# Block A of a two-block decoder trunk takes its 128-column samples' segment first instead of last in every stage

### What does this kernel compute?

```python
for l in range(DEPTH):
    mod = (c_act @ w_ada[l] + b_ada[l]).reshape(n, N_MOD, D_MODEL)
    sh1, sc1, g1, sh2, sc2, g2 = (mod[:, i] for i in range(N_MOD))
    h = modulate(rmsnorm(x, norm_g[l, 0]), sh1, sc1)
    if l % 2 == 0:
        y, sa, sb = even_mixer(h, hist_a[e], hist_b[e], ...)
    else:
        y, sv = odd_mixer(h, w_in_c[o], ...)
    x = x + g1[:, None, :] * y
    h = modulate(rmsnorm(x, norm_g[l, 1]), sh2, sc2)
    x = x + g2[:, None, :] * (jnp.square(jax.nn.relu(h @ w_ff1[l])) @ w_ff2[l])

def even_mixer(h, hist_a, hist_b, w_in, conv_a_w, ...):
    a_val, a_gate, b_x, b_b, b_c = jnp.split(h @ w_in, ...)
    a = a_val * jax.nn.sigmoid(a_gate)
    a = causal_dwconv(jnp.concatenate([hist_a, a], axis=1), conv_a_w) + conv_a_b
    a = jax.nn.silu(layernorm(a, ln_a_g, ln_a_b))
    bx = b_c * b_x
    b = b_b * causal_dwconv(jnp.concatenate([hist_b, bx], axis=1), conv_b_w)
    return jnp.concatenate([a, b], axis=-1) @ w_out, ...

def odd_mixer(h, w_in, b_in, ...):
    u, v = jnp.split(jax.nn.gelu(h @ w_in + b_in), 2, axis=-1)
    v = layernorm(v, ln_v_g, ln_v_b)
    s = jnp.einsum('hts,bnshd->bnthd', ws, vc) + b_s
    return (u * s) @ w_out, v[:, -t:]
```

### What was edited?

Block A's list in SEGS becomes (2, 0, 1), which makes it equal to SEGS_A. Two places that meant "the first segment" by writing 0 now name the first of the list: the wait for a weight slot in the even mixer, and the pair of ticks in the odd mixer that make room for the two long VectorE operations on the returned rows. Block B's order is unchanged.

```diff
-SEGS = ((0, 1, 2), (0, 1))
+SEGS = ((2, 0, 1), (0, 1))
 SEGS_A = ((2, 0, 1), (0, 1))
...
                         tile = 3 * j + i
-                        if seg == 0:
+                        if seg == SEGS[b][0]:
                             pe.wait_ge(*wfull("eb", b, l, tile // 4))
...
                               bias=col(C_BU + o_ * 8 + 4 * g + oc))
-                        if oc % 2 and not (g == 0 and seg == 0 and oc < 2):
+                        if oc % 2 and not (g == 0 and seg == SEGS[b][0] and oc < 2):
                             tick()
...
-                        if g == 0 and seg == 0 and oc < 2:
+                        if g == 0 and seg == SEGS[b][0] and oc < 2:
                             rows_returned(b, l, oc)
                         elif oc % 2:
                             tick()
```

### Where does the old version spend its time?

The page is one execution under the profiler, slowest core; times in us unless marked ns, Lnnn a source line. Parts: engine busy times, 40 slices in busy tenths (PEclk is TensorE's granted clock), DMA queues, the critical chain, the costliest instruction groups (busy, mean ns, idle before and its releaser), DMA issues.

```text
span 3098.2 us, 49870 instructions; the slowest of 8 cores (3078.8 to 3098.2 us)
## 1 busy us (share of the span) xinstructions
PE 2931.6 (95%) x17906; PEld 1426.5 (46%) x17906; DVE 1397.7 (45%) x2498; ACT 1029.1 (33%) x1774; POOL 232.2 (7%) x410
## 2 busy tenths in 40 slices
PE   2798999999998999999999999999999899999997
PEld 1344455544444445554444444555444444555443
DVE  1264753343346673334325666333433767333432
ACT  2445450331233451222226445122222445122221
POOL 2100010000010110000001011000000110000000
PEclk7789999999999999999999999999999999999998
DMA  9574557734333357744344355774434343333632
GB/s 197 98 157 92 112 108 128 133 68 81 70 69 74 77 99 127 126 80 82 70 100 99 69 110 105 125 128 81 82 70 80 62 75 69 69 69 69 138 74 82
DMA packets 57607, 294.51 MB, mean 95 GB/s; under 512 B 7572, under 2 KB 20884, under 8 KB 26904
## 3 DMA queue, kind: packets, MB, share of 16 engines
q0 software_dynamic: 38736, 256.89, 45.4%
q1 hardware_dynamic: 18632, 34.42, 4.0%
HBM read 498.34 MB, written 13.24 MB: 165 GB/s over the span
## 4 chain that ended last, share of the span: by engine, by line
PE 84%; DVE 4%; DMA 4%; issue 3%; ACT 2%; POOL 1%; SPq 1%; DVEq 0%; ACTq 0%; POOLq 0%
PE ps L361 78%; DMA ring<-w_d 2%; PE ps L346 2%; PE ps L415 2%; DMA stk<-a 2%; DVE stat L1163 1%; PE ps L378 1%; SPq L1280 1%; ACT h L653 1%; POOL stat L1328 1%; POOL stat L1325 1%; PE ps L510 0%; DVE tmp L890 0%; PE ps L537 0%; DVE tmp L1198 0%
## 5 line engine op out<-in xcount | busy, mean ns | idle before, releaser
L361 PE MATMUL ps<-h,ring 128*128 128x512 bf16 (+1 forms) x7360 | 1423.4, 353 | 53.7 <-DVE tmp L1198 28.7
L361 PEld LDWEIGHTS ps<-h,ring 128*128 128x128 bf16 x7360 | 663.6, 99 | 765.2 <-issue 132.6
L361 PE MATMUL ps<-fbuf,ring 128*128 128x512 bf16 (+1 forms) x5120 | 962.3, 347 | 0.0
L697 ACT ACTIVATE gat<-ps 128x512 f32<-128x512 f32 (+1 forms) x720 | 376.7, 531 | 1027.8 <-PE ps L361 1007.0
L361 PEld LDWEIGHTS ps<-fbuf,ring 128*128 128x128 bf16 x5120 | 459.4, 98 | 483.8
L920 DVE SCALAR_TENSOR_TENSOR x<-ps,mods,x 128x512 f32<-128x512 f32 x384 | 287.3, 751 | 804.9 <-PE ps L361 804.9
L1229 DVE TENSOR_TENSOR fbuf<-gat 128x512 bf16<-128x512 f32 (+1 forms) x640 | 393.7, 626 | 465.7 <-ACT gat L697 458.2
L627 ACT ACTIVATE sq<-x 128x512 bf16<-128x512 f32 (+1 forms) x360 | 199.6, 564 | 605.9 <-DVE x L920 531.8
L1318 POOL DMA_DIRECT2D ring<-w_d x228 | 123.7, 543 | 2573.9 <-PE ps L361 2443.9
L361 PE MATMUL ps<-mo,ring 128*128 128x512 bf16 (+1 forms) x1280 | 256.7, 348 | 8.2 <-ACT mo L685 3.0
L653 ACT ACTIVATE h<-tmp,mods 128x512 bf16<-128x512 f32 x256 | 182.2, 717 | 120.3 <-DVE tmp L890 118.2
(11 more groups left out here) (96 smaller groups left out, 1044.7 us busy)
## 6 DMA issues: line engine op xcount, KB each, us to landing
ring<-w_d POOLq DMA_DIRECT2D x228, 1024.0 KB, 9.2
stk<-a SPq DMA_DIRECT2D x64, 135.0 KB, 11.5
y_d<-x SPq DMA_DIRECT2D x6, 1024.0 KB, 6.1
stk<-a POOLq DMA_DIRECT2D x32, 135.0 KB, 6.8
stk<-a POOLq DMA_DIRECT2D x32, 134.0 KB, 7.7
x<-x_d POOLq DMA_DIRECT2D x2, 2048.0 KB, 26.2
x<-x_d SPq DMA_DIRECT2D x2, 2048.0 KB, 16.5
stk<-a SPq DMA_DIRECT2D x16, 144.0 KB, 8.1
```

The source lines that it names most:

```text
L361: mm = pe.matmul(t[:, 0:n], wt[:, tile * nk + k, :], src[:, k, c0:c0 + n], start=(k == 0), stop=(k == nk - 1))
L697: act.activation(out=t[:, 0:n], in_=bank[:, 0:n], func=func).then_inc(*inc(name, *key))
```

### How long did it take before?

| what | value |
|---|---|
| time, median of 2 runs | 3089.74 us (3089.62 to 3089.85) |
| profiled execution, its own time | 3099.8 us |
| span of its slowest core (3) | 3098.2 us (cores 3078.8 to 3098.2) |
| TensorE (PE) busy | 2931.6 us, 95% |
| VectorE (DVE) busy | 1397.7 us, 45% |
| ScalarE (ACT) busy | 1029.1 us, 33% |
| GpSimd (POOL) busy | 232.2 us, 7% |
| chain that ended last | PE 84%, DVE 4%, DMA 4%, issue 3%, ACT 2% |
| PE's longest waits in total | weights for line 378 53.3 us, VectorE's line 1198 29.3, the DMA stk<-a 18.2, squares of line 627 15.3 |
| stk<-a issued by SyncE, issue to landing | 11.5 us median (64 issues of 135 KB) |

### What was expected?

The prediction took TensorE, busy for 95% of the span, to bound the kernel. Its terms, plus 6, minus 7, plus 2 and plus 1, summed to plus 2 us: 3092 us, with a range of 3080 to 3104.

### Faster or slower?

Run time stayed within half a per cent, up by 0.41%.

The kernel became a little slower. The median over all runs is 3106.36 us after (13 runs) against 3093.46 us before (12 runs). The ratio is 1.0041, 95% interval 1.0031 to 1.0051, which is 12.7 us (9.6 to 15.8) on 3093 us and far within 2%.

A forecast was written before the change was run, and what follows sets the result against it.

The forecast's parts named there:

- the new wait for vnb: Block A's odd mixer: the first gate product reads vnb's last-normed tile, so TensorE waits about 8 us for the samples' rows.
- the time can change only where TensorE waits at the seams of block A's mixers: Whole kernel: the change removes none of TensorE's work and only moves the 128-column segment; no separate size given.
- Odd mixer: plus 6 us forecast: Block A's two odd layers: work left over by the wait for vnb is done later, 2 to 4 us lost in each.
- Even mixer: minus 7 plus 2 us forecast: Block A's even mixers: a 512-column step hides the second slice's bank wait, minus 7; first slice sooner behind transfers, plus 2.
- MLPs: plus 1 us forecast: MLPs: the short segment changes places; evictions lag behind short products while a norm runs beside them, plus 1 us.
- The sentence on the other side: Strongest opposing case: slower clock after the 8 us stand and late stk transfers on every even layer, together 3110 us.

### Why was the prediction wrong?

The prediction said 3092 us, 2 us more than before, in 3080 to 3104. The ratio measured is 1.0041, 12.7 us more than before on the same chips (median 3106 us). "Within 2%" held, the sum did not.

**Main cause.** In three places, none of them the new wait for vnb, the samples' segment now comes at the start of a stage, where VectorE and ScalarE carry other work. In two of them short products stand where long ones covered that work: the first products of block A's MLPs, beside which block B's norm runs (plus 4.8 us in four layers), and block A's output projection in layer 0, where block B's first norm starts (plus 3.8 us). In the third the products are the same and VectorE is late: block B's odd mixers, beside which block A's norm runs, now with the samples' dear steps first (plus 3.8 us in two layers). With the old order put back in these three alone, and the new one kept everywhere else, the kernel took 3092.6 us against 3092.0 of before, ratio 0.9999 (0.9989 to 1.0008), although the wait for vnb (7.9 us in each odd layer) was still there.

**The step that failed first: "the time can change only where TensorE waits at the seams of block A's mixers".** This left out two terms, 7.6 us. The list of segments also orders the norm of block A, which runs in block B's stages: a samples' step costs VectorE 2.2 us against 0.75, and these steps moved from the end of the norm to its start, just before block B's gate products. With the norm's order put back alone the kernel took 3099.4 us (ratio 1.0024) and the gate products 73.5 instead of 77.7 us. The prediction also took the output projection of layer 0 for one like the others, though it alone has three banks and starts another block's norm; with its order put back alone the kernel took 3101.4 us (ratio 1.0031) and the stage 40.0 instead of 43.8 us.

**Odd mixer: plus 6 us forecast, minus 2 us measured.** The prediction saw the new wait (8 us forecast, 7.91 measured) but priced it wrongly. It had itself noted that VectorE was the limit behind it, and still charged most of the wait. Here the work that TensorE could not do ahead cost nothing, as VectorE set the end: TensorE's waits for VectorE's operation at line 1198, which frees its banks, fell from 10.2 to 4.1 us in each of these mixers, and the half clock fell on the idle time and on short products. Of the 2 us, 1.2 us is in the gate products, less than the cores differ among themselves, and 0.8 us is at the projections, where 1.4 us of waits are gone. With the order of the gate products put back alone, the wait for vnb went and the two old stands of 3.16 and 2.24 us returned; the stage, less a new stand at its end, was as long as with the change (51.3 against 51.2 to 51.5 us), and the profiled kernel as a whole 7.7 us slower, through that new stand and the slow clock behind it.

**Even mixer: minus 7 plus 2 us forecast, minus 0.3 measured.** The 5.6 us wait of the long convolution's second slice for its bank did vanish. But the waits for the convolution's transfers rose from 1.6 to 7.0 us in the two layers, where 2 us were forecast, most of it in layer 0. In layer 2, where the transfers cost only 0.9 us more, the waits for the banks that VectorE frees at lines 1046 and 1021 and for ScalarE's squares took 4.0 us. The forecast followed one wait and charged the next ones too little.

**MLPs: plus 1 us forecast, plus 4.8 measured.** The forecast named evictions that lag behind short products while a norm runs beside them, and TensorE does wait for evictions there, but that alone is not the size of it. The place cost 2.2, 1.3, 1.0 and 0.3 us in layers 0 to 3. In layers 0 to 2 one or more of VectorE's operations, normally 0.3 to 0.75 us, took 2.4 to 3.5 us while GpSimd worked beside it; in layer 3 there is none. With the MLPs' order put back alone 4.1 us returned, and the kernel took 3101.5 us (ratio 1.0031).

The sentence on the other side (3110 us, by a slower clock behind the stand and late transfers) came near the time by luck: the stand for vnb cost nothing, and the later transfers left the even mixers as long as before.

### What carries over to other kernels?

When an order is changed through a shared list, look up every loop that goes through it, those that run beside other stages above all, and price each against what the other engines do at that moment. In this kernel a short tile did best where nothing else was queued; at the start of a stage, a long tile covered the norm's roots, the table load and the leftovers of the stage before. A wait need not be a loss where the engine that it waits for sets the end of the stage anyway: the stand of 7.9 us here left the stage as long as it was. And a stage should not begin with the segment that the stage before it finishes last: where it did, TensorE stood 2.2 and 3.3 us at the seam and lost about 4 us with the slow products behind it. That the two orders differ does no harm by itself: with 2, 0, 1 followed by 0, 1, 2 the projection of layer 0 took 40.0 us, as before.

### What did the runs show of the hardware?

- Half clock cost nothing where TensorE stood. In the odd mixer of layer 1 the mean granted clock fell from 0.92 to 0.87 (mean of the cores) with the change, and the stage took 51.5 instead of 51.7 us. In block B's gate stage a fall from 0.97 to 0.90 came with 2.6 us more, 0.8 us of it longer waits; there it fell on 512-column products (3.57 us for eight instead of 1.89).
- In the MLP of block A in layer 0, VectorE's operation on x, mods and rs, 0.75 us elsewhere, took 3.52 us while GpSimd's two selections (1.11 and 1.54 us) ran; 0.75 + 1.11 + 1.54 is 3.40. The kernel before had the same with a 128-column product of squares (3.14 us instead of 0.29), where no wait of TensorE followed. The Trainium skill, in "SBUF — State Buffer", section "Who interferes with whom", says that a VectorE instruction with two SBUF inputs contends with a GpSimd instruction that reads SBUF; the trace agrees by these numbers. No run moved GpSimd's work, so its share in the MLPs' 4.8 us is argued and not measured.
